# Feed-forward block of a decoder step: Strassen block products of 264 token columns in place of plain tile products of 352

## The chip, the cores and the metric

The kernel runs on one core of a Trainium2 chip. The metric is the device time of one execution in microseconds. Three timed runs of the kernel before gave 1758.69 us (median), 1759.25 us and 1754.45 us.

Engine names in the rows: PE is the matrix engine (TensorE) and PEld its weight loads, DVE is VectorE, ACT is ScalarE, POOL is GpSimd, SP is SyncE, which issues the DMAs here.

## The reference, cut to what matters

One layer of a hybrid decoder runs on 1024 prompt tokens and 32 sample tokens (T = 1056 columns in the kernel, features on the partitions). The part that changes is its last step, the feed-forward block with a squared ReLU, and the final norm:

```python
hf = rmsnorm(x, p['norm_ff']) @ p['w_ff1']               # 1024 -> 4096
x = x + jnp.square(jax.nn.relu(hf)) @ p['w_ff2']         # 4096 -> 1024
y = rmsnorm(x, norm_final)
```

All of it is float32. Everything ahead of it (recurrent mixers, their output projection, memory attention) stays as it is.

## The kernel before, in words

The kernel is one program with an instruction list written out for each engine; the engines meet at semaphores. Nothing but these lists and the waits in them sets the order. The weights come by DMA from the SP queue, 512 KB a tile (128 x 1024).

A float32 product is made of three matmuls of rounded operands (type fp32r): high part of the weight by high part of the data, high by low, low by high. So each operand is split: the high part is a rounded copy, the low part is the operand less its high part. `split_gemm` (lines 2069, 2070 and 2071 of the profile) runs these three for each of 8 slices of the contraction, 24 matmuls into one PSUM bank.

The 4096 hidden features are worked in four groups of 1024. For a group, `up` makes 8 hidden tiles of 128 features from the 1024 features of `h`, each for three blocks of 352 tokens (`blk(b)`, BW = 352, NB = 3), and `down` adds 8 output tiles to `x`. That is 64 weight tiles in all, taken in turn; three banks `ps[0]` to `ps[2]` are used in rotation. The last 8 tiles of `down` go by token pieces of 440, 440 and 176 columns instead, with the final norm of a piece running beside the next one.

- POOL splits each weight tile (`split`, lines 1841 and 1843; 1850/1852 for the first four, 1859/1861 for the last eight): one multiplication by ones gives the high part, one subtraction the low part.
- ACT evacuates an `up` bank with three activations (ReLU, square, rounded copy; lines 2287, 2289, 2291) in `evac_relu`.
- DVE makes the low part of a hidden block (`low_hidden`, line 2522), and adds a `down` bank to `x` (`down_residual`, line 2533; line 2578 in the last eight tiles, with 2563, 2567 and 2571 for the final norm).
- Ahead of the block, `norm` (line 1933), `scaled` (line 2404), `high` and `low` (line 2409) make `h` and its parts from `x`, block after block; the last matmuls ahead of it are the output projection of the attention (line 1921).

The tiles that the names in the rows stand for: `ps` PSUM banks; `feat_r`, `regH_r`, `rows_r`, `regW_r`, `ext_r` the rounded views of the buffers that hold hidden data, h's low parts and weight parts; `regW` and `ext` raw weights; `regA` x; `regH` h.

## Time and profile before

| | |
|---|---|
| span of the profiled execution | 1750.2 us, no other time is given for it |
| timed runs | 1754.45 to 1759.25 us, median 1758.69 us |
| PE busy | 1691.8 us (97%), 15076 matmuls |
| weight loads busy | 1540.0 us (88%) |
| DVE / ACT / POOL busy | 708.7 / 519.0 / 472.4 us (40% / 30% / 27%) |
| DMA | 100.45 MB, mean 57 GB/s |
| feed-forward block on PE | from 994.85 us to the end of the matmul that starts at 1740.46 us |

The span is the time from the first to the last instruction of one execution; the timed runs hold some microseconds more around it. A row of a timeline gives the start, the duration, the engine, the line, the operation, its output and inputs, how many instructions are merged, and in brackets the idle time ahead of it and what ended it. Matmuls overlap: the time from the start of one to the start of the next is what one costs in a stream, and the duration in the row is longer. The busy share of PE says little for that reason. A window's row gives busy time and number of instructions of each engine in a stretch, the granted clock of PE (1.00 is 2.4 GHz, 0.50 is 1.2 GHz) and the DMA share.

### The profile page before, as it was taken

Reading aid. Unit: us, or ns where it says so; the run is one execution under the profiler, and the core shown is the slowest. Engines: PE = TensorE matmul, PEld = TensorE weight load, DVE = VectorE, ACT = ScalarE, POOL = GpSimd, SP = SyncE. Lnnn points to the kernel's source line nnn. Section 1 sums busy time; section 2 is a strip of 40 time slices with the busy share of each in tenths; the row PEclk is TensorE's granted clock in tenths of the full one; section 3 lists DMA queues with packets and bytes.
Section 4 is the critical chain, followed back from the end, with each engine's and each line's share of the span. In section 5 each row is a group of like instructions: output and inputs, shape, how many; then the busy total and the mean of one; then the engine's idle time right before and its main releaser. Section 6 shows DMA issues by size and latency. Waiting matters only on the chain.

```text
span 1750.2 us, 35592 instructions
## 1 busy us (share of the span) xinstructions
PE 1691.8 (97%) x15076; PEld 1540.0 (88%) x15076; DVE 708.7 (40%) x1415; ACT 519.0 (30%) x1152; POOL 472.4 (27%) x303
## 2 busy tenths in 40 slices
PE   8999989999998998999999999999999999999997
PEld 5666679999988987599975699999999999999997
DVE  7655576730555657547344731111111111111135
ACT  4443645211333432312253443003300231023211
POOL 1010213332121211514002043334433344333620
PEclk9999999999899998899999999999999999999999
DMA  4110011112323216301060011111111111111202
GB/s 151 55 38 25 25 48 37 37 49 43 58 53 60 43 27 248 122 13 49 25 265 1 1 49 49 38 46 49 48 49 43 41 48 48 48 49 37 83 0 100
DMA packets 53265, 100.45 MB, mean 57 GB/s; under 512 B 7856, under 2 KB 35872, under 8 KB 52880
## 3 DMA queue, kind: packets, MB, share of 16 engines
q1 hardware_dynamic: 52032, 96.25, 17.6%
q0 software_dynamic: 1104, 2.32, 0.5%
q8 instruction: 101, 1.65, 0.4%
q14 instruction: 28, 0.23, 0.0%
HBM read 90.38 MB, written 7.58 MB: 56 GB/s over the span
## 4 chain that ended last, share of the span: by engine, by line
PE 57%; DVE 3%; ACT 1%; issue 0%; POOL 0%; DMA 0%; DVEq 0%; POOLq 0%; ACTq 0%
PE ps L2069 14%; PE ps L2070 14%; PE ps L2071 14%; PE ps L1921 3%; PE ps L1929 3%; PE ps L1927 3%; PE ps L1928 3%; PE ps L1892 1%; PE ps L1962 1%; PE ps L1901 1%; PE ps L2001 0%; DVE acc L2358 0%; PE ps L1989 0%; PE ps L1878 0%; DVE acc L2355 0%
## 5 line engine op out<-in xcount | busy, mean ns | idle before, releaser
L2069 PE MATMUL ps<-feat_r,rows_r 128*128 128x352 f32 (+2 forms) x1392 | 450.6, 324 | 1.5 <-POOL regW_r L1852 0.9
L2071 PE MATMUL ps<-feat_r,regW_r 128*128 128x352 f32 (+2 forms) x1080 | 347.0, 321 | 0.0
L2069 PEld LDWEIGHTS ps<-feat_r,rows_r 128*128 128x128 f32 x1392 | 261.4, 188 | 3.0 <-POOL regW_r L1852 1.2
L2070 PE MATMUL ps<-regH_r,rows_r 128*128 128x352 f32 x768 | 246.4, 321 | 0.0
L2071 PEld LDWEIGHTS ps<-feat_r,regW_r 128*128 128x128 f32 x1080 | 202.6, 188 | 0.6
L2070 PE MATMUL ps<-feat_r,rows_r 128*128 128x352 f32 (+2 forms) x624 | 200.8, 322 | 0.0
L2287 ACT ACTIVATE feat<-ps 128x352 f32<-128x352 f32 x96 | 44.6, 465 | 474.1 <-PE ps L2071 474.0
L2522 DVE TENSOR_TENSOR feat_r<-feat,feat_r (+1 forms) x96 | 53.0, 553 | 308.1 <-ACT feat_r L2291 308.1
L449 PE MATMUL ps<-regH,regW 128*128 128x352 f32 x528 | 164.0, 465 | 4.0 <-DVE regH L855 3.8
L449 PEld LDWEIGHTS ps<-regH,regW 128*128 128x128 f32 x528 | 99.2, 191 | 60.2 <-issue 6.2
L1841 POOL TENSOR_TENSOR rows_r<-regW,cst 128x1024 fp32r<-128x1024 f32 x39 | 73.9, 1895 | 272.4 <-PE ps L2071 272.4
L2070 PEld LDWEIGHTS ps<-regH_r,rows_r 128*128 128x128 f32 x768 | 144.3, 188 | 0.2
L2533 DVE TENSOR_TENSOR regA<-ps,regA 128x352 f32 x72 | 37.8, 525 | 232.3 <-PE ps L2071 232.3
L441 PE MATMUL ps<-regA_ra,more_ra 128*128 128x352 f32 x384 | 127.6, 332 | 3.8 <-DVE regH_ra L960 3.6
L442 PE MATMUL ps<-regH_ra,more_ra 128*128 128x352 f32 x384 | 124.0, 323 | 0.0
L443 PE MATMUL ps<-regA_ra,regW_ra 128*128 128x352 f32 x384 | 124.0, 323 | 0.0
L2070 PEld LDWEIGHTS ps<-feat_r,rows_r 128*128 128x128 f32 x624 | 117.3, 188 | 0.4
L2071 PE MATMUL ps<-feat_r,ext_r 128*128 128x352 f32 (+2 forms) x360 | 115.7, 321 | 0.0
L1843 POOL TENSOR_TENSOR regW_r<-regW,rows_r 128x1024 fp32r<-128x1024 f32 x39 | 98.4, 2523 | 3.1
L407 POOL TENSOR_TENSOR more_ra<-regW,cst 128x1024 fp32r<-128x1024 f32 x16 | 31.6, 1978 | 224.5 <-PE ps L443 137.7
L1255 PE MATMUL ps<-regH,regA 64*64 64x64 f32 (+1 forms) x2040 | 85.8, 220 | 3.0 <-issue 2.8
L1255 PEld LDWEIGHTS ps<-regH,regA 64*64 64x64 f32 x2040 | 75.4, 139 | 3.9 <-issue 3.2
(489 smaller groups left out, 3211.2 us busy)
## 6 DMA issues: line engine op xcount, KB each, us to landing
regW<-w_ff_in SPq DMA_DIRECT2D x45, 512.0 KB, 3.4
regW<-w_in_in SPq DMA_DIRECT2D x27, 512.0 KB, 3.4
regA<-xT_in SPq DMA_DIRECT2D x6, 1408.0 KB, 15.5
ext<-w_ff_in SPq DMA_DIRECT2D x15, 512.0 KB, 3.4
regA<-scr SPq DMA_DIRECT2D x48, 96.0 KB, 3.6
feat<-cv_in SPq DMA_DIRECT2D x8, 512.0 KB, 14.7
regH<-ck_in SPq DMA_DIRECT2D x8, 512.0 KB, 8.3
yT_out<-regA SPq DMA_DIRECT2D x8, 440.0 KB
```

The costliest lines, as they stand in the source:

```text
L441: pe.matmul(bank[:, 0:BW], hi, in_hi[:, k, blk(b)], start=(k == 0), stop=False)
L442: pe.matmul(bank[:, 0:BW], hi, in_lo[:, k, blk(b)], start=False, stop=False)
L443: ins = pe.matmul(bank[:, 0:BW], lo, in_hi[:, k, blk(b)], start=False, stop=(k == KT - 1))
L449: ins = pe.matmul(bank[:, 0:BW], ring[n % 3][:, k * P:(k + 1) * P], hv[:, k, blk(b)], start=(k == 0), stop=(k == KT - 1))
L1255: ins = pe.matmul(out[e], lhs[e, p, 0:CW], rhs[e], start=start, stop=stop)
L1841: pool.tensor_tensor(w_hi[k % 2], ring4[k], ones[:, 0:1].to_broadcast([P, KT * P]), ALU.mult).then_inc(sem("w_hi"), 1)
L1843: pool.tensor_tensor(w_lo[k], ring4[k], w_hi[k % 2], ALU.subtract).then_inc(sem("w_lo"), 1)
L1921: ins = pe.matmul(ps[i % 3][:, 0:BW], w[:, k * P:(k + 1) * P], rhs(k), start=(k == 0), stop=(k == kt - 1))
L2069: pe.matmul(bank[:, 0:w_], hi, rhs_hi(k, b), start=(k == 0), stop=False)
L2070: pe.matmul(bank[:, 0:w_], hi, rhs_lo(k, b), start=False, stop=False)
L2071: ins = pe.matmul(bank[:, 0:w_], lo, rhs_hi(k, b), start=False, stop=(k == KT - 1))
L2522: dve.tensor_tensor(hid_lo[:, at_, blk(b)], hid[:, at_, blk(b)], hid_hi[:, at_, blk(b)], ALU.subtract)\
```

## The change

The four groups become eight units (`up` and `down` of each group), and a unit is a product of 1024 x 1024 weights with 1024 x 1056 data. One level of Strassen's algorithm (in the form with sums that are used again) cuts both into 2 x 2 blocks of 512 features and 528 tokens (`HALF`), and makes seven block products (`PRODUCTS`) instead of eight. A block product has four output tiles of 128 features by two token pieces of 264 (`TQ`): eight slots, each with a PSUM bank of its own, all eight open at a time, and 4 x 3 matmuls to a slot. So a unit has 7 x 8 x 12 = 672 matmuls of 264 columns, and the block 5376, where it had 4608 of mostly 352.

The sums of blocks that the algorithm needs are new work: of weights on POOL (`weight_sum`), of data on DVE (`to_basis`, `operand_sum`), of products partly in the banks (products 1, 4 and 6 go on in the bank of the product ahead) and partly as banks are read. The high part of a weight moves from POOL to ACT (`weight_high`); POOL keeps the low part. The data of a product is split as a block of 4 x 528 in two halves of 1056 elements (`operand_high` on ACT, `operand_low` on DVE). In an `up` unit ACT reads the banks of products 0, 1 and 4, and DVE those of 2, 3, 5 and 6; in a `down` unit DVE reads all. The loops are written out. The feed-forward weights arrive as eight tiles per unit, in block order, laid out on the host.

Core of the diff:

```diff
+HALF, TQ = T // 2, T // 4
+UNITS, PRODUCTS = 8, 7
...
+                def product(n, at_, slot):
+                    p, j, s = n % PRODUCTS, slot // 2, slot % 2
+                    h = 2 * n + j // 2
+                    if at_ == 0:
+                        if n < 2:
+                            pe.wait_ge(sem("h_lo"), KT + 4 * (n + 1))
+                        else:
+                            pe.wait_ge(sem("m_lo"), 2 * (n - 1))
+                    if at_ == 0 or order(n)[at_ - 1] // 4 < slot // 4:
+                        pe.wait_ge(sem("w_lo"), h + 1)
+                    if n:
+                        pe.wait_ge(*read_done(n - 1, slot))
...
+                    for k in range(4):
+                        c = ((j % 2) * 4 + k) * P
+                        hi, lo = O_HI[h % 4][:, c:c + P], O_LO[h % 4][:, c:c + P]
+                        x_hi, x_lo = (v[n % 3][:, k, s * TQ:(s + 1) * TQ] for v in (V_HI, V_LO))
+                        bank = ps[slot][:, 0:TQ]
...
+                        pe.matmul(bank, hi, x_hi, start=begins, stop=False, skip_group_check=over)
+                        pe.matmul(bank, hi, x_lo, start=False, stop=False, skip_group_check=over)
+                        ins = pe.matmul(bank, lo, x_hi, start=False, stop=(k == 3), skip_group_check=over)
+                    ins.then_inc(sem("slot_done"), 1)
...
+                def slot_free(h):
+
+                    if h >= 4:
+                        pool.wait_ge(sem("slot_done"), 4 * (h - 3))
...
+                for n in range(NG):
+                    for q in range(2):
+                        weight_low(n, q)
+                        if n % PRODUCTS in (1, 2, 4, 5):
+                            weight_sum(n + 1, q)
...
+                def weight_high(n, q):
+                    h, (u_, p) = 2 * n + q, divmod(n, PRODUCTS)
+                    if h >= 4:
+                        act.wait_ge(sem("slot_done"), 4 * (h - 3))
...
+                    act.activation(O_HI[h % 4], src[q] if src else O_SUM[h % 4], ACT.Copy).then_inc(sem("w_hi"), 1)
...
+                def fourth_square(n, q):
+                    c, u_ = pair(hid_parts[3], q), n // PRODUCTS // 2
+                    act.wait_ge(sem("dve_read"), read_count(n, 4 * q + 3))
+                    act.wait_ge(sem("c21_sum"), 2 * u_ + q + 1)
+                    act.activation(c, c, ACT.Relu).then_inc(sem("c22_relu"), 1)
+                    act.wait_ge(sem("c22_relu"), 2 * u_ + q + 1)
+                    act.activation(c, c, ACT.Square).then_inc(sem("c22"), 1)
+
+                for n in range(NG):
+                    for slot in range(SLOTS):
+                        if slot in (0, 4) and n + 1 < NG:
...
+                            weight_high(n + 1, slot // 4)
+                        if read_by_act(n):
+                            hidden_read(n, slot)
+                            if n % PRODUCTS == 1 and slot in (3, 7):
+                                first_square(n, slot // 4)
+                        if slot in (2, 6) and n + 2 < NG:
+                            operand_high(n + 2, slot // 4)
+                        if up_unit(n) and n % PRODUCTS == 6 and slot in (5, 7):
+                            fourth_square(n, slot // 6)
...
+                for n in range(NG - 1):
+                    u_, p = divmod(n, PRODUCTS)
+                    nxt = n + 2
+                    for slot in range(SLOTS):
+                        if not read_by_act(n):
+                            read(n, slot)
+                        if nxt < NG:
+                            if slot in (0, 1) and nxt % PRODUCTS in (3, 4, 5):
+                                operand_sum(nxt, slot)
+                            if slot < 4 and nxt % PRODUCTS == 2 and (nxt == 2 or not up_unit(nxt)):
+                                to_basis(nxt, slot % 2, slot // 2)
+                            if slot in (4, 7):
+                                operand_low(nxt, slot // 6)
+                        if up_unit(n):
+                            if p == 5 and slot in (3, 7):
+                                c21_sum(n, slot // 4)
+                            if p == 6 and slot in (0, 1):
+                                relu_square(pair(hid_parts[2], slot), (sem("c21_sum"), 2 * (u_ // 2) + slot + 1)).then_inc(sem("c21"), 1)
+                            if p == 6 and slot in (3, 7):
+                                relu_square(pair(hid_parts[1], slot // 4), (sem("dve_read"), read_count(n, slot))).then_inc(sem("c12"), 1)
```

`weight_low` is one subtraction of 128 x 1024 on POOL that waits for `w_hi` of its half; `weight_sum` is two additions or subtractions per half ahead of product 2 and one ahead of products 3, 5 and 6. At the end, the last product takes its slots in the order 0, 2, 4, 6, 1, 3, 5, 7; the sums of squares come from PE by 12 float32 matmuls with ones of 264 columns (three of 440, 440 and 176 before), and after the last slot DVE makes the reciprocal and the eight scalings of two token pieces of 264, one piece after the other.

On POOL, two weights in the middle of the block stood like this before (`rows_r` takes the high part, `regW_r` the low part):

```order
L1841 TENSOR_TENSOR rows_r_9176<-regW,cst 128x1024
L1842 REGISTER_ALU
L1843 TENSOR_TENSOR regW_r_9174<-regW,rows_r_9176 128x1024
L1840 ISA
L1841 TENSOR_TENSOR rows_r_9176<-ext,cst 128x1024
```

Now the list from product 1 to product 3 of a unit reads as follows (`o_hi`, `o_lo` parts of a weight half, `o_sum` and `raw` sums and raw halves):

```order
L1893 TENSOR_TENSOR o_lo0_9194<-regW,o_hi0_9190 128x1024
L1901 TENSOR_TENSOR raw0_9202<-raw0_9202,raw2_9204 128x1024
L1904 TENSOR_TENSOR raw0_9202<-raw0_9202,regW 128x1024
L1893 TENSOR_TENSOR o_lo1_9195<-ext,o_hi1_9191 128x1024
L1901 TENSOR_TENSOR raw1_9203<-raw1_9203,raw3_9205 128x1024
L1904 TENSOR_TENSOR raw1_9203<-raw1_9203,regW 128x1024
L1893 TENSOR_TENSOR o_lo2_9196<-raw0_9202,o_hi2_9192 128x1024
L1909 TENSOR_TENSOR o_sum0_9198<-raw0_9202,regW 128x1024
L1893 TENSOR_TENSOR o_lo3_9197<-raw1_9203,o_hi3_9193 128x1024
L1909 TENSOR_TENSOR o_sum1_9199<-raw1_9203,regW 128x1024
L1893 TENSOR_TENSOR o_lo0_9194<-o_sum0_9198,o_hi0_9190 128x1024
```

The multiplications by ones are gone; between the subtractions for products 1, 2 and 3 stand the sums of the products behind them.

On DVE, a piece of `down` before, one bank after the other:

```order
L2531 ISA
L2533 ISA
L2533 TENSOR_TENSOR regA<-ps0,regA 128x352
L2531 REGISTER_ALU
L2533 ISA
L2533 TENSOR_TENSOR regA<-ps1,regA 128x352
```

Now the passage from the last product of an `up` unit into product 0 of the `down` unit (`hid0` to `hid3` are the four blocks of the hidden data, `v_hi` and `v_lo` the parts of the data of a product):

```order
L2696 SCALAR_TENSOR_TENSOR hid1_9207<-hid1_9207 128x1056
L2666 TENSOR_TENSOR regA<-regA,ps0 128x264
L2644 TENSOR_TENSOR hid1_9207<-hid3_9209,hid1_9207 128x1056
L2666 TENSOR_TENSOR regA<-regA,ps1 128x264
L2644 TENSOR_TENSOR hid1_9207<-hid3_9209,hid1_9207 128x1056
L2666 TENSOR_TENSOR regA<-regA,ps2 128x264
L2647 TENSOR_TENSOR hid1_9207<-hid1_9207,hid0_9206 128x1056
L2666 TENSOR_TENSOR regA<-regA,ps3 128x264
L2647 TENSOR_TENSOR hid1_9207<-hid1_9207,hid0_9206 128x1056
L2666 TENSOR_TENSOR regA<-regA,ps4 128x264
```

Between the reads of banks there stand now instructions of 1056 elements that read two SBUF tensors.

## Rows read from the trace of the kernel before

**Rows 1.** Page: the span, and the chain that ended last.

```profile
span 1750.2 us, 35592 instructions
PE ps L2069 14%; PE ps L2070 14%; PE ps L2071 14%; PE ps L1921 3%; PE ps L1929 3%; PE ps L1927 3%; PE ps L1928 3%; PE ps L1892 1%; PE ps L1962 1%; PE ps L1901 1%; PE ps L2001 0%; DVE acc L2358 0%; PE ps L1989 0%; PE ps L1878 0%; DVE acc L2355 0%
```

**Rows 2.** Who waited for whom in the block: total, times, longest.

```profile
ACT feat L2287 <- PE ps L2071: 474.0, 92, 94.2
POOL rows_r L1841 <- PE ps L2071: 363.3, 52, 7.4
```

**Rows 3.** Windows: 352 columns at half clock, then in the block.

```profile
core 0: us, PE busy (x) PEld busy (x) DVE busy (x) ACT busy (x) POOL busy (x), PEclk, DMA share, GB/s
250.20:257.00 6.80, 5.60 (x17) 5.13 (x18) 5.54 (x4) 2.40 (x5) 0.00 (x0) 0.50 0.01 2
1030.00:1130.00 100.00, 100.00 (x630) 100.00 (x628) 15.59 (x27) 23.77 (x49) 39.63 (x18) 1.00 0.15 48
```

**Rows 4.** Timeline of PE: 33 matmuls of 440 columns, 46 of 176, first and last.

```profile
1711.81 0.37 PE L2069 MATMUL ps<-feat_r 128*128 128x440 f32 x1
...
1718.23 0.36 PE L2071 MATMUL ps<-feat_r,regH_r 128*128 128x440 f32 x1
...
1718.61 0.28 PE L2071 MATMUL ps<-feat_r,regW_r 128*128 128x176 f32 x1
...
1723.64 0.28 PE L2071 MATMUL ps<-feat_r,regW_r 128*128 128x176 f32 x1
```

**Rows 5.** Timelines of POOL and DVE, instructions that meet.

```profile
1020.82 1.89 POOL L1850 TENSOR_TENSOR rows_r<-ext,cst 128x1024 fp32r<-128x1024 f32 x1
1022.79 2.57 POOL L1852 TENSOR_TENSOR ext_r<-ext,rows_r 128x1024 fp32r<-128x1024 f32 x1
...
1021.62 1.48 DVE L2522 TENSOR_TENSOR feat_r<-feat,feat_r 128x352 fp32r<-128x352 f32 x1 [3.00 <-ACT feat_r L2291]
1026.59 0.53 DVE L2522 TENSOR_TENSOR feat_r<-feat,feat_r 128x352 fp32r<-128x352 f32 x1 [3.49 <-ACT feat_r L2291]
...
1103.53 2.40 POOL L1843 TENSOR_TENSOR regW_r<-regW,rows_r 128x1024 fp32r<-128x1024 f32 x1
...
1105.45 0.53 DVE L2533 TENSOR_TENSOR regA<-ps,regA 128x352 f32 x1 [3.31 <-PE ps L2071]
```

**Rows 6.** Groups by form: count | busy us, mean ns | idle before.

```profile
L2377 DVE TENSOR_TENSOR feat_r<-feat,rows_r 128x1056 fp32r<-128x1056 f32 x2 | 2.4, 1252 | 0.0
L2578 DVE TENSOR_TENSOR regA<-ps,regA 128x440 f32<-128x440 f32 x16 | 9.9, 617 | 51.4 <-PE ps L2071 51.4
L2578 DVE TENSOR_TENSOR regA<-ps,regA 128x176 f32<-128x176 f32 x8 | 2.7, 340 | 8.0 <-PE ps L2071 8.0
L2161 ACT ACTIVATE rows_r<-feat 128x1056 fp32r<-128x1056 f32 x2 | 2.0, 1067 | 0.0
L2287 ACT ACTIVATE feat<-ps 128x352 f32<-128x352 f32 x96 | 44.6, 465 | 474.1 <-PE ps L2071 474.0
```

**Rows 7.** Timeline where the block begins, PE and DVE.

```profile
994.85 0.59 PE L2069 MATMUL ps<-feat_r,rows_r 128*128 128x352 f32 x1
...
998.51 0.52 DVE L2397 TENSOR_TENSOR acc<-acc 128x352 f32<-128x352 f32 x1
998.95 2.27 DVE L2409 TENSOR_TENSOR regH_r<-regH,feat_r 128x352 fp32r<-128x352 f32 x5
...
1001.12 2.35 DVE L2401 RECIPROCAL more<-more 128x352 f32<-128x352 f32 x1
```

**Rows 8.** Timeline of the end: last matmul of the block, ones, final norm.

```profile
1740.46 0.27 PE L2071 MATMUL ps<-feat_r,regH_r 128*128 128x176 f32 x1
...
1742.84 0.57 PE L2113 MATMUL ps<-feat,cst 128*128 128x176 f32 x2 [2.11 <-DVE feat L2563]
...
1743.88 1.25 DVE L2567 RECIPROCAL feat<-feat 128x176 f32<-128x176 f32 x1 [1.10 <-ACT feat L2311]
1745.17 2.59 DVE L2571 SCALAR_TENSOR_TENSOR regA<-regA,par,feat 128x176 f32<-128x176 f32 x8
```

More of the change, by code:

```diff
@@ new lines, in build, with up_unit, order, read_by_act @@
+        x_parts = (xv[:, 0:4, first], xv[:, 0:4, second], xv[:, 4:8, first], xv[:, 4:8, second])
+        NG = UNITS * PRODUCTS
+        SLOTS = 8
+        ACT_READS = (0, 1, 4)
+        def up_unit(n):
+            return (n // PRODUCTS) % 2 == 0
+        def order(n):
+            return (0, 2, 4, 6, 1, 3, 5, 7) if n == NG - 1 else tuple(range(SLOTS))
+        def read_by_act(n):
+            return up_unit(n) and n % PRODUCTS in ACT_READS
+        def read_count(n, at_):
+            return SLOTS * sum(read_by_act(m) == read_by_act(n) for m in range(n)) + at_ + 1
@@ new lines, in read_done, with sum_count, based, basis @@
+        def read_done(n, slot):
+            return sem("act_read" if read_by_act(n) else "dve_read"), read_count(n, order(n).index(slot))
+        def sum_count(n):
+            return 2 * sum(m % PRODUCTS in (3, 4, 5) for m in range(n))
+        def based(n):
+            return 0 if up_unit(n) else n // PRODUCTS // 2 + 1
+        def basis(n):
+            return h_parts if up_unit(n) else hid_parts
+        def stored(n):
+            a, b, c, d = basis(n)
+            return {0: a, 1: c, 2: b, 6: d}.get(n % PRODUCTS)
@@ new lines, in last_norm, with second_pieces @@
+                def last_norm(bank, s, pieces):
+                    pe.wait_ge(sem("dve_read"), read_count(NG - 1, bank // 2))
+                    for at_, (piece, count) in enumerate(pieces):
+                        pe.wait_ge(*count)
+                        ins = pe.matmul(ps[bank][:, 0:TQ], ones, piece, start=(at_ == 0), stop=(at_ == len(pieces) - 1))
+                    ins.then_inc(sem("f_ps"), 1)
+                def second_pieces(s):
+                    cols = slice(s * TQ, (s + 1) * TQ)
+                    return [(sq_low[3][:, cols], (sem("f_sum2"), 3))] + [(sq_high[j][:, cols], (sem("f_sq2"), 4 + 4 * s + j + 1)) for j in range(4)]
@@ new lines, in _ @@
+                for n in range(NG):
+                    for at_, slot in enumerate(order(n)):
+                        product(n, at_, slot)
+                        if n == 0 and at_ == 0:
+                            norm(1, 2)
+                        if n == NG - 1 and at_ == 3:
+                            for s in range(2):
+                                last_norm(2 * s, s, [(sq_first[0][:, s * TQ:(s + 1) * TQ], (sem("f_sum"), KT - 1))])
+                        if n == NG - 1 and at_ == 5:
+                            last_norm(4, 0, second_pieces(0))
@@ L2272, in _ @@
                     square(1, 1, n)
+                for q in range(2):
+                    weight_high(0, q)
                 for n in range(KT):
@@ L2592, in constants @@
+                read(n, 3)
+                last_scaled(places[0], range(4, 6))
+                read(n, 5)
+                last_scaled(places[0], range(6, KT))
+                read(n, 7)
+                last_inverse(1, 3, places[1])
+                last_scaled(places[1], range(KT))
+                last_inverse(2, 4, places[2])
+                last_scaled(places[2], range(KT))
 def constants():
```

488 lines of the change are left out of this document (258 added, 230 removed).

## The prediction

> **What bounds the kernel now.** I read the page first: its chain of work is PE almost alone, 14% for each of the three lines of `split_gemm` in a span of 1750.2 us [rows 1]. Then who waits for whom: ACT waits 474.0 us and POOL 363.3 us for PE [rows 2], and no wait of PE on either is of a size with these. So in the block every other engine has time over. Then the windows, for the clock and the real cost of a matmul: 630 matmuls of 352 columns in 100 us at a granted clock of 1.00 (2.4 GHz) are 158.7 ns each [rows 3]. The timeline of the last tiles gives the other widths: 32 steps from 1711.81 to 1718.23 make 200.6 ns for 440 columns, 45 steps from 1718.61 to 1723.64 make 111.7 ns for 176 [rows 4]. The reader should see that 176 columns cost far more than half of 352: under some width the columns no longer set the cost. Of the block's 745.7 us, 4032 x 158.7 + 384 x 200.6 + 192 x 111.7 ns = 738.4 us are stream, and 7.3 us the start and the norm.
>
> **Fewer matmuls, but narrower.** 5376 matmuls of 264 columns take the place of the 4608. 264 columns stand in no row. Below, the cost is bounded by the 176-column row, 111.7 ns. Above, by 352's cost per column, 119.0 ns; the line through 352 and 440 gives 116.8. The neighbour on the wide side is in the region where columns set the cost, so I take 118: 5376 x 0.118 = 634.4 us, **-104.0 us** (bounds -98.6 and -137.9). A unit is then 79.3 us, a product 11.3, a slot 1.42.
>
> The Trainium skill, "TensorE: Matmul & The Clock Gate", section "Back-to-back issue gap", gives a warm matmul as its columns at 2.4 GHz plus about 2.5 ns. That makes 149.2 ns for 352 and 185.8 for 440; the rows show 158.7 and 200.6, so it is some 6 to 8% low here [rows 3, 4]. By it 264 columns would be an estimated 112.5 ns, and the sum 30 us lower; the rows decide.
>
> **Work that is now on POOL.** Per unit 14 low parts and 10 sums of 128 x 1024, where a group half had 16 operations. Alone, one takes 2.40 us, with about 0.08 to the next (1020.82 + 1.89 is 1022.71, and the next begins at 1022.79) [rows 5]: 24 x 2.48 = 59.5 us of 79.3. But the same rows show an interference. A DVE subtraction with two SBUF inputs began at 1021.62, inside a POOL operation, took 1.48 us in place of its usual 0.53, and ended at 1023.10, 0.39 after POOL's end; the POOL operation behind it took 2.57 in place of 2.40. A DVE addition with one input in PSUM, at 1105.45, lay inside a POOL operation and kept its 0.53. My reading is that such a DVE operation waits until POOL is between two operations, and POOL then begins late by 0.17 us for 352 columns.
>
> Now DVE has 26 such operations in an `up` unit (14 low parts, 6 operand sums, 2 of `c21_sum`, 4 of `relu_square`) and 24 in a `down` unit (with 4 of `to_basis`), each of 1056 elements, 1.25 us alone [rows 6], 0.72 more than the 0.53. If POOL loses the whole difference, that is 0.17 + 0.72 = 0.89 us an operation, 25 x 0.89 = 22.3 a unit, and POOL comes to 59.5 + 22.3 = **81.8 us** of 79.3: POOL is the bound by 2.5 us a unit, 20 us in all. The bounds of this cost: nothing (POOL keeps its cover), and a DVE that never finds POOL idle (a rival, below). I take the value in between since the row shows both sides of one such meeting.
>
> **Where PE waits for the passage between units.** The last product of `up` is read, then follow `fourth_square` on ACT, `to_basis` on DVE, and the high and low parts for product 2 of `down`; `operand_high` stands in ACT's order ahead of `weight_high` of a later product, so what holds it holds the weights too. Two products of cover (22.7 us) lie against a chain of two reads (0.4), two ACT operations (1.07 each [rows 6]), four `to_basis` (1.25 each, with 1 to 2 us of waiting for POOL), and two splits: about 19 to 25 us. I take +2 us at each of 4 joints and +4 in the first unit, whose ACT stands behind the norm of the third token block: 12 us. With POOL's 20 that is **+32 us** (bounds 0 and what the rival below gives).
>
> **Edits that cost nothing.** ACT has per unit 14 high parts of weights and 14 of operands, 28 x 1.07 = 30 us, and in `up` 24 reads of 0.40 and 6 more operations of 1.07, 46 of 79 us (a read of 352 columns takes 465 ns) [rows 6]; it is covered by PE, and without cover in a product it would cost what exceeds 11.3 us there. DVE's reads: 340 ns at 176 columns and 617 at 440 [rows 6] give 0.43 at 264; 56 in a `down` unit are 24.1 us, with 24 x 1.25 = 54.1 of 79.3, before waiting. DMA: 512 KB tiles, eight a unit, 53 GB/s, against the window's 48 now [rows 3]; a tile is asked for a product or more ahead, and late ones would show as POOL and ACT waiting for SP. Eight open banks: a slot's bank is asked for again 11.3 us after it closed, and a read is 0.43.
>
> **Start and end.** Now the first block begins when 8 low parts of a 352-column block are made, at 994.85 [rows 7]. Product 0 needs the low parts of 528 columns, four tiles of the second block more. DVE's addition at 998.51 ends at about 998.95, and the five low parts behind it take 2.27 us in one run [rows 7]. In the new list the fourth of these comes at about 998.7, **+3.9 us** (bounds 2 and 6). At the end now: the last matmul is issued at 1740.46, then comes read, square, ones, root, reciprocal 1.25 us, eight scalings 2.59 us, for 176 columns [rows 8], and the span ends at 1750.2, so 9.7 us. The new tail has the last two token pieces of 264: reciprocals of 1.25 x 1.5 = 1.88 and scalings of 2.59 x 1.5 = 3.9, twice, and a read of 0.43, together 12.0, then the last store as now (from 1747.76 to 1750.2, 2.4): 14.4, taken as **+4.5**. Twelve matmuls with ones in place of three (a pair of 176 columns: 0.57 [rows 8]) are **+2**.
>
> **Sum.** -104.0 + 32 + 3.9 + 2 + 4.5 = -61.6 us. The span of 1750.2 becomes 1688.6. The median of the runs is 8.5 us above that span, and this offset stays: 1758.7 - 61.6 = **1697 us**. What a measurement can tell from no change is about 0.3%, 5.3 us.
>
> **Rival 1: the interference is hidden, PE stays the bound.** For it: POOL's own work is 59.5 of 79.3, DVE's 54, and before they met in one place without a wait of PE. Against: the sum 81.8. Stalls then are some 5 us in place of 32: -88.6, 1670; at 116.8 ns 1664, at the floor of 111.7 ns 1636.
>
> **Rival 2, the other side: DVE is the bound.** If each DVE operation with two SBUF inputs waits for a whole POOL operation, a `down` unit is 54.1 + 24w on DVE, an `up` unit 13.8 + 32.5 + 26w. The gain is gone when a unit takes 83.3 + 61.6/8 = 91.0 us, so at waits of w = 1.54 us in `down` and 1.72 in `up`. The one meeting shown waited about 0.95 us (1.48 less 0.53), a random one would wait half of 2.40, and only if DVE regularly comes just behind a POOL start is it 2.0: then a unit is some 100 us and the time about 1830. Waits between, 1.25 to 1.5 us, give 1722 to 1753, still faster.
>
> **Rival 3: the clock falls.** The block now rotates three banks at 1.00 with no wait. Short waits of PE in every product could let it fall; at 0.50 (1.2 GHz), with 17 matmuls busy for 5.60 us, one is 329 ns for 158.7 [rows 3], so half the time of such a stretch is lost. One stretch of 6.8 us per unit would be 8 x 3.5 = 28 us, 1725; the gain is gone at 119 us of half clock. Against it: nothing in the block of before falls.
>
> The Trainium skill, "TensorE: Matmul & The Clock Gate", section "A second HAM failure mode: psum-queue depth-cycling", says that matmuls which cycle over PSUM banks can leave PE idle for moments, and the clock then swings. No run here shows it; three cycled banks held 1.00 [rows 3].
>
> **Rival 4: the columns no longer set the cost at 264.** If weight loads are the limit already (a load of 128 columns per matmul stays, whatever the width), the stream could cost more than 119 ns. The rows speak against it: 176 columns run at 111.7 ns with the same loads [rows 4]. Without any stall the gain would be gone at (738.4 - 3.9 - 2 - 4.5)/5376 = 135.4 ns; at 125 to 140 ns the times are 1703 to 1784.
>
> **How the numbers follow.** Forecast with units of 82 to 86 us, 1682 to 1722: 0.48. Rival 1, 1636 to 1682: 0.22. Waits part of the way to rival 2, 1722 to 1753: 0.12. Rival 2 itself: 0.08, of which 0.01 within 0.3%. Rival 3: 0.04. Rival 4: 0.06, a third of it slower. Faster is 0.48 + 0.22 + 0.12 + 0.02 + 0.03 = 0.87, the same 0.04, slower 0.09. A range of 1660 to 1740 leaves out the low end of rival 1, the upper part of the waits, rival 2 and some of rivals 3 and 4, together not quite 0.2; the forecast's own is 1682 to 1722.
>
> **What the new profile would show.** Spacing of matmuls of 264 columns: 118 ns, at a granted clock of 1.00. POOL busy in its block for over 95% of the time, with operations longer than 2.40 us. DVE operations of 1056 elements well above 1.25 us on the mean. PE waiting for POOL's low parts of weights (`w_lo`) and for DVE's `m_lo`, about 32 us in all, most at the joints and in products 2, 3, 5 and 6, whose sums POOL makes. First matmul at about 998.7, the tail 14.4 us. I am wrong if PE waits less than 10 us or more than 60, if POOL idles for PE a third of the time, or if the spacing lies outside 112 to 119 ns.

## The result, and the profile after

| | before | after |
|---|---|---|
| median of the timed runs | 1757.2 us (1754.5 to 1759.3, 4 runs) | 1740.8 us (1736.7 to 1745.0, 4 runs) |
| ratio | | 0.9909, 95% interval 0.9889 to 0.9929 |
| span of the profiled execution | 1750.2 us | 1739.4 us |
| feed-forward block, first to last matmul | 994.85 to 1740.46, 745.6 us | 1006.46 to 1722.16, 715.7 us |
| from the last matmul to the end | 9.7 us | 17.2 us |

The kernel became 16 us (0.9%) faster, where 61.6 us were forecast. The direction was right, the size was not, and 1740.8 lies just outside the range.

The page of the changed kernel, its span and the chain of work that ended last, which answer to [rows 1]:

```profile
span 1739.4 us, 37076 instructions
DVE 2%; issue 1%; ACT 0%; DVEq 0%
```

The chain no longer runs through PE: it can be followed back only through the last 3% of the span, which are DVE's. So the page's chain says nothing here on the block, and the windows have to. First the whole block, and a stretch of 100 us without a wait, which answers to the second row of [rows 3]; then five stretches: the first unit; products 1 and 2 of a `down` unit, a joint; six products later in that pair of units; the last product; the end.

```profile
core 0: us, PE busy (x) PEld busy (x) DVE busy (x) ACT busy (x) POOL busy (x), PEclk, DMA share, GB/s
1006.46:1722.16 715.70, 674.38 (x5392) 669.19 (x5393) 647.18 (x589) 289.70 (x358) 599.26 (x190) 0.98 0.13 42
1180.00:1280.00 100.00, 100.00 (x824) 100.00 (x824) 81.76 (x72) 47.33 (x62) 86.33 (x29) 1.00 0.20 66
...
1006.40:1082.20 75.80, 63.23 (x482) 61.95 (x483) 71.89 (x53) 29.76 (x46) 58.87 (x19) 0.95 0.07 22
1288.90:1320.70 31.80, 26.31 (x195) 25.92 (x194) 31.80 (x25) 10.28 (x10) 31.64 (x11) 0.89 0.00 1
1379.10:1449.20 70.10, 70.10 (x579) 70.10 (x578) 63.96 (x50) 34.74 (x46) 61.46 (x20) 1.00 0.18 61
1698.90:1722.30 23.40, 17.01 (x113) 15.70 (x113) 21.34 (x30) 7.44 (x16) 2.53 (x1) 0.93 0.01 4
1722.30:1739.40 17.10, 3.17 (x12) 1.44 (x10) 14.35 (x26) 2.12 (x5) 0.00 (x0) 0.68 0.70 248
```

The reader is to see three things. Where nothing waits, six products (576 matmuls; the window's 579 hold three that overlap its edge) take 70.1 us: **121.7 ns a matmul**, 11.69 us a product. At a joint, two products take 31.8 us for 23.4, DVE is busy for all of it and POOL for all but 0.2 us, and the granted clock is 0.89 on the mean: behind a wait PE ran at the lower of its two levels (1.2 GHz) for a part of it. And PE waits in few places. Start to start, each of the 56 products takes 11.6 to 11.9 us, except these:

| place | over 11.69 us a product |
|---|---|
| first unit (products 0, 1, 2 and 4) | 0.7 + 9.1 + 2.8 + 4.8 = 17.4 us |
| products 1 and 2 of the four `down` units | 7.8, 8.4, 7.7, 7.7 = 31.5 us |
| elsewhere in the middle | 0.7 us |
| last product | 11.6 us |

In sum that is 61 us of 715.7. About 11 us of them are matmuls behind a wait that run at half clock (119 steps of 0.135 to 0.26 us).

Now a joint from near, the timelines of POOL and of DVE, and the two matmuls of PE that waited (start, duration, and in brackets the idle time ahead):

```profile
1274.12 2.41 POOL L1893 TENSOR_TENSOR o_lo<-regW,o_hi 128x1024 fp32r<-128x1024 f32 x1 [6.00 <-ACT o_hi L2320]
1283.44 2.83 POOL L1893 TENSOR_TENSOR o_lo<-regW,o_hi 128x1024 fp32r<-128x1024 f32 x1 [6.91 <-ACT o_hi L2320]
1286.23 3.41 POOL L1901 TENSOR_TENSOR raw<-raw,raw 128x1024 f32<-128x1024 f32 x1
1289.72 3.32 POOL L1904 TENSOR_TENSOR raw<-raw,regW 128x1024 f32<-128x1024 f32 x1
1292.99 3.40 POOL L1893 TENSOR_TENSOR o_lo<-ext,o_hi 128x1024 fp32r<-128x1024 f32 x1
...
1303.08 3.41 POOL L1893 TENSOR_TENSOR o_lo<-raw,o_hi 128x1024 fp32r<-128x1024 f32 x1
...
1282.77 1.25 DVE L2644 TENSOR_TENSOR hid<-hid,hid 128x1056 f32<-128x1056 f32 x1
1283.94 0.42 DVE L2666 TENSOR_TENSOR regA<-regA,ps 128x264 f32<-128x264 f32 x1
1284.28 3.11 DVE L2644 TENSOR_TENSOR hid<-hid,hid 128x1056 f32<-128x1056 f32 x1
1287.31 0.42 DVE L2666 TENSOR_TENSOR regA<-regA,ps 128x264 f32<-128x264 f32 x1
1287.65 3.11 DVE L2647 TENSOR_TENSOR hid<-hid,hid 128x1056 f32<-128x1056 f32 x1
1291.03 3.12 DVE L2647 TENSOR_TENSOR hid<-hid,hid 128x1056 f32<-128x1056 f32 x1
...
1296.44 0.39 PE L2147 MATMUL ps<-v_hi,o_hi 128*128 128x264 f32 x1 [1.45 <-POOL o_lo L1893]
...
1306.58 0.56 PE L2147 MATMUL ps<-v_hi,o_hi 128*128 128x264 f32 x1 [4.05 <-issue]
```

POOL's instructions alone take 2.41 us and DVE's 1.25, as at 1274.12 and 1282.77. From 1284 on they go in step, one and one, every 3.4 us: DVE's of 1287.65 ends at 1290.76, 1.04 us after POOL's of 1289.72 began, and that one takes 0.9 us longer than alone. Reading banks (0.42 us, one input in PSUM) is not slower. So the one meeting in [rows 5] was the rule, and both sides pay: 1.0 us POOL, up to 1.9 us DVE.

PE's two waits in this joint end 0.05 and 0.1 us behind two of POOL's low parts (1292.99 + 3.40 = 1296.39, and 1303.08 + 3.41 = 1306.49), and it is the same at the other three joints. The profile names POOL for the first of the two alone; the second stands under "issue", time for which the profile shows nothing that PE waited for. That the low part is what PE waited for there is read from these times.

What the meetings do to the groups of the whole block (count | busy us, mean ns):

```profile
L2661 DVE TENSOR_TENSOR v_lo<-v_sum,v_hi 128x1056 fp32r<-128x1056 f32 x48 | 127.1, 2649 | 0.1
L2647 DVE TENSOR_TENSOR hid<-hid,hid 128x1056 f32<-128x1056 f32 x8 | 24.9, 3115 | 0.0
L1893 POOL TENSOR_TENSOR o_lo<-o_sum,o_hi 128x1024 fp32r<-128x1024 f32 x48 | 153.5, 3212 | 0.0
```

### The profile page after: what moved, and what is told of

Read it like the earlier page. It is cut to its first block and busy times, and to the rows that moved or that the text cites. A ratio compares the mean times of both kernels' runs of the same rounds, so it can differ in the third digit from the quotient of the medians.

```text
span 1739.4 us, 37076 instructions
## 1 busy us (share of the span) xinstructions
PE 1630.8 (94%) x15862; PEld 1478.0 (85%) x15862; DVE 1224.1 (70%) x1765; ACT 653.7 (38%) x1193; POOL 792.3 (46%) x367
## 5 line engine op out<-in xcount | busy, mean ns | idle before, releaser
L2147 PE MATMUL ps<-v_hi,o_hi 128*128 128x264 f32 x1792 | 517.5, 289 | 39.1 <-issue 20.6
L2148 PE MATMUL ps<-v_lo,o_hi 128*128 128x264 f32 x1792 | 513.4, 287 | 0.0
L2149 PE MATMUL ps<-v_hi,o_lo 128*128 128x264 f32 x1792 | 512.9, 286 | 0.0
L2147 PEld LDWEIGHTS ps<-v_hi,o_hi 128*128 128x128 f32 x1792 | 341.7, 191 | 44.0 <-issue 22.7
L2148 PEld LDWEIGHTS ps<-v_lo,o_hi 128*128 128x128 f32 x1792 | 342.0, 191 | 0.2
L2149 PEld LDWEIGHTS ps<-v_hi,o_lo 128*128 128x128 f32 x1792 | 341.9, 191 | 0.0
L1893 POOL TENSOR_TENSOR o_lo<-o_sum,o_hi 128x1024 fp32r<-128x1024 f32 x48 | 153.5, 3212 | 0.0
L409 POOL TENSOR_TENSOR more_ra<-regW,cst 128x1024 fp32r<-128x1024 f32 x16 | 31.8, 1990 | 224.6 <-PE ps L445 138.2
L2661 DVE TENSOR_TENSOR v_lo<-v_sum,v_hi 128x1056 fp32r<-128x1056 f32 x48 | 127.1, 2649 | 0.1
L1893 POOL TENSOR_TENSOR o_lo<-raw,o_hi 128x1024 fp32r<-128x1024 f32 x32 | 105.4, 3294 | 13.3 <-ACT o_hi L2320 13.3
L2666 DVE TENSOR_TENSOR regA<-regA,ps 128x264 f32<-128x264 f32 x224 | 86.3, 418 | 21.1 <-PE ps L2149 21.0
```

The source lines that it names most:

```text
L1893: pool.tensor_tensor(O_LO[h % 4], src[q] if src else O_SUM[h % 4], O_HI[h % 4], ALU.subtract).then_inc(sem("w_lo"), 1)
L2147: pe.matmul(bank, hi, x_hi, start=begins, stop=False, skip_group_check=over)
L2148: pe.matmul(bank, hi, x_lo, start=False, stop=False, skip_group_check=over)
L2149: ins = pe.matmul(bank, lo, x_hi, start=False, stop=(k == 3), skip_group_check=over)
L2661: dve.tensor_tensor(pair(V_LO[v], q), pair(V_SUM[v] if src is None else src, q), pair(V_HI[v], q), ALU.subtract)\
L2666: dve.tensor_tensor(x_, x_, ps[slot][:, 0:TQ], op).then_inc(sem("dve_read"), 1)
```

## Experiments

**Theory** (called L at first, and P from the ninth run on): POOL and a DVE instruction with two SBUF inputs cannot run at the same time, and where both have much to do at once, PE waits. The rivals put the waits down to the order of ACT's list (O), to POOL's burst of six instructions ahead of product 2 (B), to the length of DVE's list or any work of two engines at once (G, D). A last one, S, has the two engines' work as a sum, whoever waits. The first four runs leave parts of the work out, or do them twice.

**POOL's work cut to 8 columns.** For each POOL instruction of the block:

```diff
-pool.tensor_tensor(W2[q], W2[q], W22[q], ALU.add).then_inc(sem("w_sum"), 1)
+pool.tensor_tensor(W2[q][:, 0:8], W2[q][:, 0:8], W22[q][:, 0:8], ALU.add).then_inc(sem("w_sum"), 1)
...
-hi, lo = O_HI[h % 4][:, c:c + P], O_LO[h % 4][:, c:c + P]
+hi, lo = O_HI[h % 4][:, c:c + P], O_HI[h % 4][:, c:c + P]
```

> Every POOL instruction of the feed-forward block works on 8 columns instead of 1024, PE takes the high part of a weight where it took the low part, and ACT rounds the raw block where it rounded a sum; so the low parts and sums of weights are left out, all waits stay. Theory L (a DVE instruction with two SBUF inputs and a POOL instruction take turns, which makes 1.25 us into about 3.1 and 2.40 into about 3.4, and the joints, the first unit and the last product wait for that): DVE instructions of 1056 elements fall to about 1.25 us, each up-to-down joint loses at most 2 us instead of 7.9, the first unit 6 or less instead of 17, the time is 35 to 50 us below the changed kernel. Rival O (the order of ACT's list holds the weights back, whatever the two engines cost): the joints keep 5 to 8 us each and the gain is under 20 us. Either way, if matmuls of 264 columns cost 121.7 ns because of traffic of the other engines, the spacing falls towards 118; if not, it stays.

Measured: 1683.4 us (2 runs), 57 us under the changed kernel, more than the 35 to 50 expected. All products take 11.7 us but the first (14.0) and the last (16.9); no joint loses anything. DVE's group by itself, in this kernel:

```profile
L2661 DVE TENSOR_TENSOR v_lo<-v_sum,v_hi 128x1056 fp32r<-128x1056 f32 x48 | 60.1, 1252 | 23.5 <-ACT v_hi L2368 23.5
```

1252 ns in place of 2649. ACT's order is unchanged, so O falls. The spacing stays at 121.7 ns (two units take 163.6 us, 1344 matmuls), so it isn't a matter of POOL's traffic; it stays in the next run too, with DVE's work cut.

**DVE's work cut to 8 elements**, in the same manner, POOL whole:

> DVE's instructions with two SBUF inputs in the block (low parts, operand sums, change of basis, c21, squares, difference of x) work on 8 elements instead of 1056, PE takes the high part of the data where it took the low part and ACT rounds a stored block where it rounded a sum; POOL and all waits stay whole. Theory L: POOL's instructions fall from 3.3 to about 2.40 us, the joints nearly vanish (0 to 2 us), the gain is 35 to 50 us. Rival B (POOL's burst of six instructions before product 2 is the limit by itself): each joint still loses 3 us or more, waiting for w_lo.

Measured: 1686.0 us (2 runs), 55 us under the changed kernel. POOL's instructions take 2.41 us, and PE waits only in the first two and the last product. POOL's burst is there as before, so B falls too.

**DVE's full time, but with one SBUF input.** The run that decides: each DVE instruction with two SBUF inputs becomes a reciprocal of 176 ones, which takes as long by itself but has one SBUF input. The values that these instructions made are left out, and PE and ACT take others that are there.

```diff
-dve.tensor_tensor(pair(V_SUM[n % 3], q), left, right, ALU.subtract).then_inc(sem("m_sum2"), 1)
+dve.reciprocal(pair(V_SUM[n % 3], q)[:, 0, 0:176], ones[:, 0:1].to_broadcast([P, 176])).then_inc(sem("m_sum2"), 1)
```

> Each DVE instruction with two SBUF inputs in the block is replaced by a reciprocal of 176 elements of ones, which has one SBUF input and took the same 1.25 us in the kernel before; PE takes high parts of the data for low parts and ACT rounds stored blocks for sums, so these values are left out; POOL and all waits stay whole. Theory P (POOL and a DVE instruction with two SBUF inputs share something that only one of them can use, and the sum of both is the bound): both engines keep their full time and no longer collide, so the reciprocals take 1.25 us and POOL's instructions 2.40, the joints lose 0 to 2 us, and the time is 1680 to 1692 us, as when DVE's work was cut to nothing. Rival G (any work of both at once, or the length of DVE's list, makes the loss): the time stays above 1720 us.

Measured: 1695.0 us (1691.8 and 1698.1; ratio 0.9658 to the kernel before). Groups of DVE and POOL:

```profile
L2661 DVE RECIPROCAL v_sum<-cst 128x176 f32<-128x176 f32 x108 | 134.6, 1247 | 87.9 <-ACT v_hi L2368 87.7
L2655 DVE RECIPROCAL v_sum<-cst 128x176 f32<-128x176 f32 x48 | 59.1, 1238 | 0.0
...
L1893 POOL TENSOR_TENSOR o_lo<-o_sum,o_hi 128x1024 fp32r<-128x1024 f32 x48 | 115.3, 2417 | 1.2 <-ACT o_hi L2320 1.0
```

Both engines have as many instructions as in the changed kernel, as long as those take alone; neither is slowed, and every product from 2 to 54 takes 11.7 us. The median is 3 us above the range given; the profiled execution, with 1691.8, is in it, and what is left over the other two runs is mostly in products 0 and 1 (3.4 and 5.2 us) and in when the block begins (below). G falls: what they cannot share is what a second SBUF input needs. One rival is left by the edit itself, since a reciprocal handles 176 elements for 1056 and so moves less data in the same time. Against it stand the bank reads: 264 elements in 0.41 us, with one input and the output in SBUF, at nearly the pace of the instructions of 1056, and beside them POOL kept its 2.42 us in this run. The Trainium skill says this in "SBUF — State Buffer", section "Who interferes with whom": a DVE instruction with two SBUF inputs contends with a GpSimd instruction that reads SBUF, and one with at most one SBUF input (outside its two-port modes) doesn't. The same page of the Trainium skill, section "Summary: rules for kernel authors", adds that the one that comes second waits until the first has finished. The traces agree in all three points: 3.1 us for 1.25 with two SBUF inputs, no slowing with one, and POOL's instruction of 1289.72 runs on for 2.28 us, nearly its whole 2.41, after DVE's has ended.

**Widths.** The price of 264 columns by itself: one width per unit.

```diff
+w_ = (264, 352, 440, 240, 220, 200, 176, 128)[n // PRODUCTS] if p not in (0, 2, 3, 5) or k else max(264, (264, 352, 440, 240, 220, 200, 176, 128)[n // PRODUCTS])
...
-bank = ps[slot][:, 0:TQ]
+bank = ps[slot][:, 0:w_]
```

> The matmuls of unit 0 to 7 have 264, 352, 440, 240, 220, 200, 176 and 128 columns (those that start a bank at least 264); columns are left out or done twice, so only the spacing inside a slot is read. If a matmul costs its columns plus a fixed time, the spacings lie on one line through 352 (159.4 ns) and 264 (121.7 ns), which gives 111 for 240 and 102 for 220, until a floor is met. If the floor of about 112 to 116 ns seen at 176 columns is reached smoothly, 240 and 220 cost more than the line, 114 to 118 ns, and 264 is already raised by it. With a sharp floor 264 stays on the line.

Of this run (one execution, 1822.4 us) only the spacing is read. Timeline of PE, first and twelfth matmul of a slot (11 steps) at 264, 352, 240 and 176 columns:

```profile
1080.62 0.28 PE L2149 MATMUL ps<-v_hi,o_hi 128*128 128x264 f32 x1
...
1081.96 0.28 PE L2151 MATMUL ps<-v_hi,o_lo 128*128 128x264 f32 x1
...
1184.85 0.32 PE L2149 MATMUL ps<-v_hi,o_hi 128*128 128x352 f32 x1
...
1186.61 0.32 PE L2151 MATMUL ps<-v_hi,o_lo 128*128 128x352 f32 x1
...
1386.24 0.27 PE L2149 MATMUL ps<-v_hi,o_hi 128*128 128x240 f32 x1
...
1387.47 0.27 PE L2151 MATMUL ps<-v_hi,o_lo 128*128 128x240 f32 x1
...
1602.10 0.28 PE L2149 MATMUL ps<-v_hi,o_hi 128*128 128x176 f32 x1
...
1603.33 0.28 PE L2151 MATMUL ps<-v_hi,o_lo 128*128 128x176 f32 x1
```

That is 122, 160, 112 and 112 ns; the medians over the slots of products 1, 4 and 6, in which all twelve matmuls have the same width, are 201 at 440 columns, 160 at 352, 122 at 264, 112 at 240, and 111.7 to 112 at 220, 200 and 176. So the floor is sharp and is met at about 240; 264 is above it, on a slope of 0.43 ns a column between 352 and 264. A column at 2.4 GHz is 0.417 ns, so 264, 352 and 440 columns are 110, 147 and 183 ns, and what is left over that is 12 ns at 264, 13 at 352 and 17 at 440 for each matmul.

**Four attempts to shift the meetings.** First, the sums for product 2 earlier on POOL, in its idle time ahead of product 1:

```diff
-                        if n % PRODUCTS in (1, 2, 4, 5):
+                        if n % PRODUCTS in (2, 4, 5) or n == 1:
                             weight_sum(n + 1, q)
+                    if n and n % PRODUCTS == 0:
+                        for q in range(2):
+                            weight_sum(n + 2, q)
```

> POOL makes the four sums for product 2 right after the low parts of product 0, in all units but the first; nothing is left out. At the joint POOL stood idle for 6.9 us ahead of the low part of product 1 and then had six instructions of 3.4 us. Theory L: with the sums in the idle time POOL no longer collides with the change of basis on DVE, which falls from 3.1 to about 1.25 us an instruction; each of the four joints loses 0 to 3 us instead of 7.9, the time falls by 20 to 30 us. Rival O: what ends last is ACT's order, so each joint keeps 5 us or more, and the gain is under 10 us.

Measured: 1739.4 us, ratio 0.9913 (0.9890 to 0.9937): nothing. Each joint loses 6 to 7 us in products 0 and 1 and 2 more later: now DVE's squares and low parts ahead of the change of basis meet the sums. This expectation of L was wrong: it took the idle time of POOL for free, but DVE used it. The result is the one that O had forecast, but O had fallen with the run of 8 columns on POOL.

POOL's instructions in two pieces of 512, and in four of 256 (the same with 4):

```diff
+def cut(out, left, right, op):
+    w_ = KT * P // 2
+    for i in range(2):
+        c = slice(i * w_, (i + 1) * w_)
+        ins = pool.tensor_tensor(out[:, c], left[:, c], right[:, c], op)
+    return ins
```

> Each POOL instruction of 1024 columns in the block becomes two of 512; nothing is left out. Theory L: a DVE instruction with two SBUF inputs waits for the POOL instruction that is running, so its wait halves: DVE's 1056-element instructions in the joints fall from 3.1 to about 2.1 us, and the change of basis is done some 4 us earlier; POOL pays a fixed time of 0.2 to 0.3 us per instruction more (24 a unit, 5 to 7 us) and as many lock waits as before. The joints fall from 7.9 to 2 to 5 us, the time by 10 to 25 us. Rival S (what counts is the sum of the two engines' work, not who waits for whom): POOL's longer work makes the joints as long or longer, 0 to 10 us slower.

> The same with four instructions of 256 columns. Theory L: DVE's instructions fall to about 1.6 to 1.8 us, but POOL's own work rises by the fixed time of 72 more instructions a unit, 15 to 20 us, to 75 to 80 us, with lock waits over the 81.8 us that PE needs for a unit: no better than two pieces, and products in the middle of a unit begin to wait for low parts of weights. Rival S: clearly slower than the changed kernel, by 15 us or more.

Measured: 1756.3 us with two pieces (ratio 0.9997, 0.9983 to 1.0012), 1788.6 with four (1.0206, 1.0155 to 1.0257), 16 and 48 us above the changed kernel; S had given 0 to 10, and 15 or more. At a joint with two pieces, DVE and POOL:

```profile
1292.31 2.00 DVE L2654 TENSOR_TENSOR hid<-hid,hid 128x1056 f32<-128x1056 f32 x1
1294.57 2.01 DVE L2654 TENSOR_TENSOR hid<-hid,hid 128x1056 f32<-128x1056 f32 x1
...
1293.16 4.59 POOL L1893 TENSOR_TENSOR raw<-raw,raw 128x512 f32<-128x512 f32 x2
1297.82 4.43 POOL L1893 TENSOR_TENSOR raw<-raw,regW 128x512 f32<-128x512 f32 x2
```

DVE's instructions fall to 2.0 us, as expected, but two pieces of POOL take 4.5 us for 3.4, since now a DVE instruction comes in after each piece; the second half of product 1 then waits 6.6 us for POOL's low part, which stands behind the sums, and the joints lose 10 to 13 us. So what DVE waits is not the whole cause: at a joint the sum of both takes the time, as rival S said, though the loss with two pieces is larger than its range.

The additions ahead of the last product moved behind the reads:

```diff
-                        if n == NG - 2 and slot % 2:
-                            last_add(slot // 2)
+                    if n == NG - 2:
+                        for j in range(4):
+                            last_add(j)
```

> The eight additions of 528 elements that DVE makes between its reads of the last product but one stand behind these reads; nothing is left out. Now they take 2.46 us each while POOL works and hold back the reads of four banks, so PE loses 8.6 us in the last product. Theory L: PE's loss falls to 2 us or less, the additions come when POOL has ended (0.67 us each), the time falls by 5 to 9 us. Rival: DVE's list after the last product sets the end anyway, so what PE gains is lost again, and the time falls by less than 3 us.

Measured: 1738.2 us, ratio 0.9890 (0.9862 to 0.9918), 2.5 us under the changed kernel, and the two intervals overlap. The eight additions take 5.4 us in place of 12.5, PE still loses 11.0 us in the last product, most of it waiting for DVE's sums of squares ahead of the ones, and DVE works to the end with one break of 1.2 us. The rival held.

ACT's order in the first product, the data for product 2 last:

```diff
-                        if slot in (2, 6) and n + 2 < NG:
+                        if slot in (2, 6) and 0 < n < NG - 2:
                             operand_high(n + 2, slot // 4)
+                        if n == 0 and slot == 7:
+                            operand_high(2, 0)
+                            operand_high(2, 1)
```

> In the first product ACT takes its reads of banks and the high part of the second weight half ahead of the high parts of the data for product 2, which wait for the change of basis on DVE; nothing is left out. ACT stood 12.5 us at that place. If this order is the cause of the first unit's loss, product 1 loses 3 us or less instead of 9 and the time falls by 6 to 9 us. If DVE's chain behind the norm (8 scalings, 4 of the change of basis, low parts, operand sums) is what ends last, the wait only moves on to product 2 and the time falls by less than 3 us.

Measured: 1744.4 us (1736.4 to 1745.6), ratio 0.9921 (0.9891 to 0.9950): no gain. Product 1 loses 5.7 us in place of 9.1, but product 0 loses 3.3 for 0.7 and product 4 8.9 for 4.8: the wait moves, and not to product 2, as expected.

**Less to share.** A sum of 1024 columns keeps POOL 2.41 us, but DVE would be done in 1.21. Moving sums from POOL to DVE makes the sum of both smaller:

```diff
-                        if n % PRODUCTS in (1, 2, 4, 5):
-                            weight_sum(n + 1, q)
...
+                        if nxt < NG and slot in (5, 7) and nxt % PRODUCTS in (3, 5, 6):
+                            weight_sum(nxt, slot // 6)
+                        if nxt < NG and slot > 3 and nxt % PRODUCTS == 2:
+                            second_sum(nxt, (slot - 4) // 2, slot % 2)
```

Here `weight_sum` and `second_sum` are the same additions and subtractions in DVE's list. In the first of the next two runs only the sums for products 3, 5 and 6 move, in the second all ten.

> The sums of weights for products 3, 5 and 6 (six a unit) are made by DVE instead of POOL; nothing is left out. Theory P: a sum of 1024 takes the shared thing 2.4 us from POOL and some 1.2 from DVE, so two units need about 14 us less of it, 153 instead of 167 of the 164 that PE needs; joints lose 3 us or less, the time falls by 15 to 30 us against the changed kernel. Rival D (DVE is the bound by its own list, as the more loaded engine with 90% busy): 12 more instructions in two units make it 0 to 20 us slower.

> DVE makes all ten sums of weights of a unit, also the four for product 2, which then stand in its list behind the change of basis; POOL keeps the low parts; nothing is left out. Theory P: 24 us less of the shared thing in two units, 143 of 164; PE is the bound in the middle and the time falls by 20 to 35 us against the changed kernel; at the joints four more instructions on DVE cost some 5 us against POOL's, so it is about as good as with six sums moved. Rival D: 15 us or more slower than the changed kernel.

Measured: 1734.6 us with six (ratio 0.9877, 0.9842 to 0.9911), 1722.8 with all (0.9811, 0.9758 to 0.9863), 6 and 18 us under the changed kernel; the 6 are not clear of the scatter (the two intervals overlap), the 18 are. Both are less than expected, and six sums much less than ten: those for products 3, 5 and 6 lie mostly where PE didn't wait, the four for product 2 lie at the joint. With all ten moved two units take 168.3 us, for 171.8 in the changed kernel, and the first unit loses 9.4 us in place of 17.4. The last product, where DVE's list is on the path, loses 13.7 us for 11.6. Rival D, that DVE's longer list would cost on the whole, falls.

> All ten sums of weights on DVE and the last additions behind the reads, together; nothing is left out. If the two edits add up, the time is 1718 to 1724 us: what the moved sums gave (18 us against the changed kernel) and 0 to 4 more from the end, where the additions no longer wait for POOL. If the end is bound by DVE's own list, the second edit gives nothing again, and the time is that of the moved sums within 2 us. A time over 1730 would say that the moved sums had gained by chance.

Measured: 1724.0 us (1722.4 to 1729.7, 5 runs), ratio 0.9813 (0.9795 to 0.9831). The second edit gives nothing, as in the run by itself; the moved sums keep their gain. With the run before it, which it cannot be told from, this is the best version of the study, 33 us (1.9%) under the kernel before and 17 under the changed one. A joint of it in a window:

```profile
core 0: us, PE busy (x) PEld busy (x) DVE busy (x) ACT busy (x) POOL busy (x), PEclk, DMA share, GB/s
1281.70:1308.40 26.70, 23.85 (x194) 23.46 (x192) 26.70 (x27) 6.75 (x7) 10.88 (x4) 1.00 0.02 5
```

Two products take 26.7 us for 31.8, POOL is busy for 10.9 us in place of 31.6, and the granted clock is 1.00; DVE is still busy for all of it, and ACT (6.5 and 5.6 us for operand sums and basis) and PE (2.9 us for reads of banks) wait for DVE there.

## Why the prediction was wrong

The forecast moved the profiled span by -61.6 us, to 1688.6; it came to 1739.4. Of the 50.8 us between them, some 50 by the prediction's own terms:

- **The stream (-104.0 us): mis-sized by 19.8 us.** The step "above, by 352's cost per column, 119.0 ns" was not an upper bound. It takes a matmul to cost nothing but columns, and the rows at 352 and 440, with the line through them to 264, could not show what each matmul costs besides. Measured: 121.7 ns, 654.2 us for 634.4. Of the 3.7 ns, 1.0 was the choice of 118 under that bound, and 0.6 the reading of the window: 630 matmuls in 100 us include two or three that overlap its edges, and start to start 352 columns are 159.4 ns, not 158.7. The other 2.1 are the step by proportion itself. The estimate of 112.5 ns from the Trainium skill, "TensorE: Matmul & The Clock Gate", section "Back-to-back issue gap", is 8% low: here 12 ns come to the columns where the page has about 2.5. That section of the Trainium skill gives the formula for a matmul by itself, and says that at small widths it counts too little for a stream with weight loads.
- **The waits (+32, and +2 for the ones): 61 us, 27 more.** The mechanism was right, and its price: 1.0 us of POOL for each DVE instruction was measured, 0.89 forecast. Two steps failed. The prediction spread the cost evenly, "POOL is the bound by 2.5 us a unit", and gave +2 to each joint; but in the middle of a unit nothing waits (0.7 us in all), since POOL works ahead there, and all of it comes at the joints, where both engines start late and together: 31.5 us, against the 28 of these two terms. So that sum was near, by another way. And the same meeting was not carried to the places where DVE's own chain is on the path: the first unit was given 4 us and took 17.4, the last product 2 and took 11.6. With POOL's work cut away these losses are 2.3 and 5.2 us, so most of both is the meeting. Four `x_diff` subtractions in the first unit (11.3 us of DVE) and eight `last_add` additions around the start of the last product (12.5 us, 9.9 of them while POOL works) stand in no term of the sum. The additions are not all of it at the end: with them out of POOL's way PE still lost 11.0 us there, behind the sums of squares.
- **Start and end.** The first matmul of the block starts 4.0 us behind the last one of the projection, where it was 0.03: +3.9 as forecast. The tail was 17.2 us for 14.2, as DVE scales the first 528 tokens between its last reads. What lies ahead of the block, which the change hardly touches, ended 7.7 us later in this execution than in that of before. In the 14 profiles of this study the same last projection matmul starts between 989.1 and 1003.9 us, and the medians differ by 16.4 us where the two profiles differ by 10.8. So most of the 7.7 us is probably not the change's, but the one profile of the kernel before can't show it. And the offset of 8.5 us from span to median, which the forecast of 1697 us kept, did not stay: after the change it is 1.4 us.
- **What was left in:** 7.3 us of start and norm in the block of before stayed in the sum, though the new start was counted by itself; that works the other way. By 159.4 ns some 3 of the 7.3 us were stream.

Of the rivals, the one by which the interference is hidden is what the kernel would do without it: 1683 to 1695 us in the three runs that take it away, above the 1664 to 1670 forecast because of the stream. Waits part of the way to a DVE bound, 1722 to 1753, is where the time fell, given 0.12, but that is chance. DVE's 204 instructions of 1056 elements waited 1.2 us on the mean, and DVE was busy, waits and all, for 68 of the 82 us of an `up` unit and 83 of the 90 of a `down` unit between the first unit and the last, so it bounds no whole unit there. Nor does the range follow from the prediction's own formulas, which at 1.25 to 1.5 us give units of 81.4 to 87.7 us, partly under the 83.3 of the forecast. The clock fell only behind waits and cost some 11 of the 61 us, so it was no mechanism of its own. Of the signs named for the new profile, the starved low parts at the joints and the long DVE instructions were seen; POOL busy for over 95% was not (84% of the block), nor 118 ns. Two of the prediction's signs of being wrong came true: waits of 61 us, just over 60, and a spacing of 121.7 ns, over 119.

Is POOL with DVE a bound for the whole, or at the joints alone? Two units hold 48 POOL instructions of 2.41 us and 50 of DVE that keep POOL off for 1.0 us each: 115.7 + 50 = 165.7 us, where PE needs 163.6 and two units took 171.8. So there was hardly any time over in which a joint's loss could have been avoided by order alone, which would explain why the four attempts to shift the meetings gave nothing or lost time. That they all had to fail is argued from this sum; that less to share gives time back is shown, by the runs with all ten sums moved.

## What to carry to other kernels

Before moving work to an idle engine, ask which instructions of two engines cannot run together, and add up both lists for the stretch in which both are needed; the busy share of each by itself (27% of POOL and 40% of DVE in the span before) says nothing on that. Where the sum neared the bound here, other orders and finer pieces didn't help; moving work to the engine that holds the shared thing for a shorter time did, and instructions with one SBUF input didn't collide at all. And a price for a size that stands in no row should be bounded with a part per instruction besides its columns, not by proportion to the nearest row.

## What the hardware showed that was not expected

- The floor of a matmul's price is sharp: 122 ns at 264 columns, 112 at 240, and 111.7 to 112 at 220, 200 and 176.
- In the run of widths, the matmuls of 128 columns that came behind two waits (0.8 and 3.8 us) stayed at half clock although they followed each other without a gap, 213 ns each. Ahead of these waits the same 128 columns ran at full clock, 111 to 115 ns each, and so did those of 176 columns. Windows of that kernel: 128 columns behind and ahead of the waits, and 176:

```profile
1743.50:1763.80 20.30, 20.30 (x97) 20.30 (x97) 9.20 (x10) 4.17 (x4) 10.39 (x4) 0.50 0.00 1
1670.50:1681.90 11.40, 11.19 (x99) 11.05 (x97) 11.40 (x12) 5.52 (x6) 4.49 (x3) 1.00 0.01 2
1602.10:1612.70 10.60, 10.60 (x97) 10.60 (x96) 10.37 (x4) 7.38 (x14) 10.52 (x4) 1.00 0.00 0
```

- An engine that waits for the other is shown as busy: POOL's 3.4 us and DVE's 3.1 hold about 1.0 and 1.9 us of waiting. DVE's 90% and POOL's 84% of the block are for a good part this.
